# Hybrid encoder layer on eight cores: two weight blocks cast twice, five vectors spread by TensorE, one group of transposes moved

## The diff under test

a_gate and a_lin are no longer stored when they are first loaded. They are read as float32 and cast a second time in the first pass, for the second block of rows, and stored then. The five vectors come in as rows of one partition, at the head of SyncE's queue; six matrix products with a column of ones spread them over the partitions into PSUM, and VectorE copies them to their places ahead of its first normalisation. The transposes of the second block's x move from the middle of the gb products to after the b_out products, with ScalarE's copies of them.

```diff
--- before.py
+++ after.py
@@ -214,6 +214,14 @@
         wsn = ybin32[:, 0:512].rearrange("p (g s) -> p g s", s=128)
         wsTf = ybin32[:, 512:1024].rearrange("p (g s) -> p g s", s=128)
         wdwr = stf
+
+
+        ROWS = [(g_mix, xst[0:1, 0, :]), (b_in[1536:2048], xst[0:1, 1, 0:512]),
+                (ln_v_g, xst[0:1, 1, 512:1024]), (ln_v_b, xst[0:1, 2, 0:512]),
+                (b_s.rearrange("g t -> (g t)"), xst[0:1, 2, 512:1024])]
+        SPREAD = [(xst[0:1, 0, 0:512], gnb[0][:, 0:512]), (xst[0:1, 0, 512:1024], gnb[0][:, 512:1024]),
+                  (ROWS[1][1], bzb[:]), (ROWS[2][1], gvb[:]), (ROWS[3][1], bvb[:]),
+                  (ROWS[4][1], bsb[:].rearrange("p g t -> p (g t)"))]
         def flat16(t):
             return t[:].rearrange("p a b -> p (a b)")
 
@@ -229,7 +237,7 @@
                 d -= n
 
 
-        PSUM_STAGES = ("cst", "wdw", "wsm", "rowsum", "wss", "hist", "state", "xT", "gate", "lin",
+        PSUM_STAGES = ("bc", "cst", "wdw", "wsm", "rowsum", "wss", "hist", "state", "xT", "gate", "lin",
                        "u", "v", "yt", "ga", "sgu", "sa", "gb", "ao", "bo", "wo", "hT2", "fg", "fu",
                        "fo0", "fo1", "conv")
         pe_ = {k: sem("pe_" + k) for k in PSUM_STAGES}
@@ -239,8 +247,7 @@
 
         d_cst = sem("d_cst")
         d_cch = sem("d_cch")
-        d_bz = sem("d_bz")
-        d_bs = sem("d_bs")
+        d_rows = sem("d_rows")
         d_ws = sem("d_ws")
         d_wss = sem("d_wss")
         d_cast = [sem("d_cast%d" % i) for i in range(4)]
@@ -248,7 +255,6 @@
         d_wout = [sem("d_wout%d" % i) for i in range(4)]
         d_xa = sem("d_xa")
         d_xst = sem("d_xst")
-        d_gm = sem("d_g_mix")
         d_xT = sem("d_xT")
         d_x0 = [sem("d_x0_%d" % i) for i in range(5)]
         d_wdw = sem("d_wdw")
@@ -257,7 +263,6 @@
         d_yout = sem("d_yout")
         d_ylast = sem("d_yout_last")
         d_state = sem("d_state")
-        d_cb = sem("d_cb")
         d_gb = sem("d_g_ffn_final")
         d_svo = sem("d_svo")
         c_mem = sem("c_mem")
@@ -297,7 +302,8 @@
 
 
         STATES = [m for m in SEQUENCE if m in (LAST, S)]
-        order = [("xT", m, i) for m, i in tiles(0)]
+        order = [("bc", 0, i) for i in range(6)]
+        order += [("xT", m, i) for m, i in tiles(0)]
         order += [("cst", 0, 0), ("wdw", 0, 0)]
         order += [("gate", m, i) for i in range(4) for m in ITERS[0]]
         order += [("lin", m, i) for m in ITERS[0] for i in range(4)]
@@ -318,12 +324,11 @@
             order += [("sgu", m, i) for m, i in T2]
             order += [("gb", m, i) for i in range(2) for m in M]
             order += [("yt", m, i) for m, i in T2]
-            order += [("gb", m, i) for i in range(2, 4) for m in M]
+            order += [("gb", m, i) for i in range(2, 8) for m in M]
+            order += [("sa", m, i) for m in M for i in range(4)]
+            order += [("bo", m, c) for c in range(8) for m in M]
             if t == 0:
                 order += [("xT", m, i) for m, i in tiles(1)]
-            order += [("gb", m, i) for i in range(4, 8) for m in M]
-            order += [("sa", m, i) for m in M for i in range(4)]
-            order += [("bo", m, c) for c in range(8) for m in M]
             order += [("ao", m, c) for c in range(8) for m in M]
             if more:
                 order += [("gate", m, i) for i in range(4) for m in ITERS[t + 1]]
@@ -419,7 +424,7 @@
                 return min(1, NIT - 1)
             if name in ("fg1", "fg3"):
                 return min(2, NIT - 1)
-            return -1 if name in ("a_gate", "a_lin", "v") else 0
+            return -1 if name == "v" else 0
 
         def cast(g):
             return LOADS[g][0] <= keep_pass(LOADS[g][1])
@@ -616,7 +621,7 @@
                 h = hT[t % 2]
                 for m, i in tiles(t):
                     if m == S:
-                        pe.wait_ge(d_bz, 16)
+                        pe.wait_ge(ev_["bc"], 3)
                     else:
                         pe.wait_ge(s_vb, tcnt(m, i) - (1 if t > 0 else 0))
                     b = take_bank("v", m, i)
@@ -634,6 +639,12 @@
                     for m in ITERS[t]:
                         project("gb", m, c, W, (c % 4) * 128)
 
+            pe.wait_ge(d_rows, 16 * len(ROWS))
+            pe.wait_ge(c_mem, 2)
+            for i, (row, _) in enumerate(SPREAD):
+                b = take_bank("bc", 0, i)
+                pe.matmul(psf(b), lhsT=ones_f[0:1, :], rhs=row, start=True, stop=True).then_inc(
+                    pe_["bc"], 1)
             pe.wait_ge(c_idb, 1)
             for m, i in tiles(0):
                 to_hT("xT", m, i)
@@ -701,9 +712,6 @@
                 gb_groups(t, 0, 2)
                 conv_rows(t)
                 gb_groups(t, 2, 4)
-                if t == 0:
-                    for m, i in tiles(1):
-                        to_hT("xT", m, i)
                 gb_groups(t, 4, 8)
 
                 pe.wait_ge(ev_["yt"], cnt("yt", *tiles(t)[-1]))
@@ -727,6 +735,9 @@
                             ins = pe.matmul(psf(b, width(m)), lhsT=Wb[:, kc, c * 128:(c + 1) * 128],
                                             rhs=ybin[:, kc, cols(m)], start=(kc == 0), stop=(kc == 3))
                         ins.then_inc(pe_["bo"], 1)
+                if t == 0:
+                    for m, i in tiles(1):
+                        to_hT("xT", m, i)
                 Wa = weights(t, "a_out")
                 pe.wait_ge(ev_["sa"], cnt("sa", M[-1], 3))
                 for c in range(8):
@@ -931,7 +942,7 @@
             def v_bias(t):
 
 
-                act.wait_ge(d_bz, 16)
+                act.wait_ge(ev_["bc"], 3)
                 for m, i in tiles(t):
                     if m == S:
                         continue
@@ -948,7 +959,6 @@
 
             act.wait_ge(c_mem, 3)
             act.dma_start(out=wdwr[0:KW, :], in_=w_dw).then_inc(d_wdw, 16)
-            act.dma_start(out=gnb[0][:], in_=g_mix.partition_broadcast(128)).then_inc(d_gm, 16)
             act.wait_ge(c_mem, 5)
             for g in x_groups(0):
                 for m, i in g:
@@ -964,8 +974,6 @@
                 "p (c k) -> p c k", k=128)[:, :, 0:32], func=AF.Copy).then_inc(ev_["wdw"], 1)
             act.wait_ge(ev_["cst"], 1)
             gate_sigmoids(0)
-            act.dma_start(out=gvb[:], in_=ln_v_g.partition_broadcast(128)).then_inc(d_cb, 16)
-            act.dma_start(out=bvb[:], in_=ln_v_b.partition_broadcast(128)).then_inc(d_cb, 16)
             act.wait_ge(ev_["wdw"], 1)
             act.wait_ge(c_idf, 1)
             for d in range(2, 4 * KW, 3):
@@ -1013,11 +1021,7 @@
                     if a + 1 < len(T2):
                         ln_root(1, *T2[a + 1])
                     yc_normal(m, i)
-                gb_sigmoids(t, 2, 4)
-                if t == 0:
-                    for m, i in tiles(1):
-                        from_hT("xT", m, i)
-                gb_sigmoids(t, 4, 8)
+                gb_sigmoids(t, 2, 8)
                 for m in M:
                     for cc in range(4):
                         act.wait_ge(pe_["sa"], cnt("sa", m, cc))
@@ -1025,6 +1029,9 @@
                                        in_=psb(bank("sa", m, cc))[:, half("sa", m, cc)][:, 0:width(m)],
                                        func=AF.Silu, scale=col("ln_a_g", cc),
                                        bias=col("ln_a_b", cc)).then_inc(ev_["sa"], 1)
+                if t == 0:
+                    for m, i in tiles(1):
+                        from_hT("xT", m, i)
                 if t + 1 < NIT:
                     gate_sigmoids(t + 1)
                 if t + 1 == NIT:
@@ -1224,7 +1231,10 @@
             dve.wait_ge(c_idf, 1)
             dve.tensor_copy(out=ident_b[:], in_=ident_f[:]).then_inc(c_idb, 1)
             dve.wait_ge(c_mem, 5)
-            dve.wait_ge(d_gm, 16)
+            for i, (_, spread) in enumerate(SPREAD):
+                dve.wait_ge(pe_["bc"], i + 1)
+                dve.tensor_copy(out=spread, in_=psf(bank("bc", 0, i))).then_inc(ev_["bc"], 1)
+            dve.wait_ge(ev_["bc"], len(SPREAD))
             for g in x_groups(0):
                 x_normal(g)
             dve.wait_ge(ev_["wdw"], 1)
@@ -1238,7 +1248,6 @@
             for m in ITERS[0]:
                 for i in range(4):
                     glu(0, i, [m])
-            dve.wait_ge(d_cb, 16 * 2)
 
             def spatial_rows():
 
@@ -1247,7 +1256,6 @@
                 dve.wait_ge(ev_["wsm"], 1)
                 dve.tensor_copy(out=wsT[:], in_=wsTf[:]).then_inc(l_wsT, 1)
                 dve.wait_ge(pe_["rowsum"], 1)
-                dve.wait_ge(d_bs, 16)
                 b = bank("rowsum", 0, 0)
                 for g in range(4):
                     ins = dve.scalar_tensor_tensor(
@@ -1396,6 +1404,8 @@
 
                 if t > 1:
                     pool.wait_ge(s_htm[0], tcnt(*tiles(t - 1)[-1]))
+                else:
+                    pool.wait_ge(pe_["bc"], len(SPREAD))
```

(6 more changed lines are left out.)

## What the kernel has to compute

```python
def layer(x, conv_hist, g_mix, w_in, b_in, ...):
    h = rmsnorm(x, g_mix)
    z = h @ w_in + b_in                 # 1024 -> 4096: a_lin, a_gate, u, v, g_a, g_b
    glu = a_lin * sigmoid(a_gate)
    yc = depthwise_causal(concat([conv_hist, glu]), w_dw, b_dw)       # 31 taps
    y_a = silu(layernorm(yc, ln_a_g, ln_a_b)) @ w_a_out + b_a_out
    vn = layernorm(v, ln_v_g, ln_v_b)
    y_b = (u * spatial_gating(vn, w_s, b_s)) @ w_b_out               # chunks of 128 rows
    x = x + (sigmoid(g_a) * y_a + sigmoid(g_b) * y_b) @ w_o
    gu = rmsnorm(x, g_ffn) @ w_ffn_in                                # 1024 -> 2 x 2816
    return x + (silu(gu[:, :2816]) * gu[:, 2816:]) @ w_ffn_out       # then a final rmsnorm
```

## Baseline

| what | us |
|---|---|
| timed runs (median of three) | 3457.12 |
| lowest and highest of them | 3401.08, 4022.65 |
| the profiled execution's own time | 3398.06 |
| its span (slowest core; all from 3385.8 to 3396.5) | 3396.5 |
| TensorE busy in it | 3318.9 (98%) |
| VectorE, ScalarE, GpSimd busy | 2449.9, 1180.8, 120.1 |

### Profiler output for the unedited kernel

One profiled execution on the slowest core, in us unless ns is written; L12 is line 12 of the kernel. 1 busy time (PEld: TensorE's weight loads), 2 busy tenths in 40 slices (PEclk: granted clock), 3 DMA queues, 4 the chain that ended last, 5 costly groups with the idle time before them and its releaser, 6 DMA issues.

```text
span 3396.5 us, 51397 instructions; the slowest of 8 cores (3385.8 to 3396.5 us)
## 1 busy us (share of the span) xinstructions
PE 3318.9 (98%) x16664; PEld 1574.1 (46%) x16987; DVE 2449.9 (72%) x4112; ACT 1180.8 (35%) x1936; POOL 120.1 (4%) x185
## 2 busy tenths in 40 slices
PE   6999999999999999999999999999999999999998
PEld 3545444444444444444444444444444444444444
DVE  5267678686877868778686877868687786877742
ACT  5431432414333252332415333241433424233231
POOL 1111010000000000000000000000000000000000
PEclk9999999999999999999999999999999999999999
DMA  9789887666474564646456474654647456464543
GB/s 211 160 170 189 271 171 226 204 169 216 161 234 152 167 212 159 232 149 205 174 167 224 146 233 149 192 191 163 211 162 229 154 167 220 152 204 150 189 146 123
DMA packets 189419, 628.50 MB, mean 185 GB/s; under 512 B 65933, under 2 KB 103877, under 8 KB 135015
## 3 DMA queue, kind: packets, MB, share of 16 engines
q1 hardware_dynamic: 68295, 471.97, 39.9%
q0 software_dynamic: 65200, 137.42, 17.4%
q10 hardware_dynamic: 55664, 15.80, 2.6%
HBM read 586.30 MB, written 64.53 MB: 192 GB/s over the span
## 4 chain that ended last, share of the span: by engine, by line
PE 91%; ACT 3%; DMA 3%; issue 1%; DVE 1%; POOL 0%; DVEq 0%; ACTq 0%; POOLq 0%
PE ps L536 57%; PE ps L816 18%; PE ps L765 6%; PE ps L627 3%; PE ps L736 3%; DMA ring<-w_ffn_in 1%; DMA ring<-w_in 1%; ACT ycsb L1024 1%; ACT RR L864 1%; PE ps L594 1%; PE ps L527 1%; PE ps L727 1%; ACT L1024 1%; PE ps L803 1%; PE ps L696 0%
## 5 line engine op out<-in xcount | busy, mean ns | idle before, releaser
L536 PE MATMUL ps<-hT,ring 128*128 128x512 bf16 (+1 forms) x9616 | 2032.1, 370 | 21.2 <-DMA ring<-w_ffn_in 4.2
L536 PEld LDWEIGHTS ps<-hT,ring 128*128 128x128 bf16 x9792 | 934.6, 98 | 1097.9 <-issue 22.8
L1089 DVE SCALAR_TENSOR_TENSOR acc<-gl,wcol,acc 128x512 f32<-128x512 bf16 x1740 | 1187.0, 742 | 0.0
L816 PE MATMUL ps<-ring,RR 128*128 128x512 bf16 x2710 | 597.8, 379 | 3.4
L864 ACT ACTIVATE RR<-ps 128x512 bf16<-128x512 f32 x374 | 209.1, 579 | 823.5 <-PE ps L536 823.3
L816 PEld LDWEIGHTS ps<-ring,RR 128*128 128x128 bf16 x2772 | 271.2, 98 | 326.8 <-issue 0.3
L1357 DVE TENSOR_TENSOR RR<-ps,RR 128x512 bf16<-128x512 f32 x374 | 245.2, 660 | 239.2 <-PE ps L536 239.1
L844 ACT ACTIVATE junk<-xa 128x1024 bf16<-128x1024 f32 x135 | 142.7, 1057 | 757.8 <-DVE xa L1370 561.5
L864 ACT ACTIVATE RR<-ps,vcol 128x512 bf16<-128x512 f32 x340 | 213.3, 670 | 179.5 <-PE ps L536 179.0
L765 PE MATMUL ps<-ring,hT 128*128 128x512 bf16 x977 | 218.5, 379 | 2.2 <-DVE hT L1316 0.5
L1300 DVE TENSOR_TENSOR hT<-ps,RR 128x512 bf16<-128x512 f32 (+1 forms) x136 | 90.1, 667 | 115.5 <-PE ps L727 115.3
(11 more groups left out here) (126 smaller groups left out, 1739.8 us busy)
## 6 DMA issues: line engine op xcount, KB each, us to landing
ring<-wscr SPq DMA_DIRECT2D x396, 1024.0 KB, 4.9
xst<-xp POOLq DMA_DIRECT2D x15, 2048.0 KB, 24.8
yp<-xa POOLq DMA_DIRECT2D x60, 512.0 KB, 6.6
xa<-xp POOLq DMA_DIRECT2D x15, 2048.0 KB, 14.6
wscr<-ring SPq DMA_DIRECT2D x27, 1024.0 KB, 9.5
ring<-wscr SPq DMA_DIRECT2D x30, 768.0 KB, 4.5
ring<-w_ffn_in POOLq DMA_DIRECT2D x40, 512.0 KB, 14.4
ring<-w_in POOLq DMA_DIRECT2D x16, 512.0 KB, 20.4
```

The source lines that it names most:

```text
L536: ins = pe.matmul(psf(b, width(m)), lhsT=W[:, kc, w0:w0 + 128], rhs=h[:, kc, cols(m)], start=(kc == 0), stop=(kc == 7))
L816: ins = pe.matmul(psf(b), lhsT=RR[:, j, tcol(m, i)], rhs=W[:, kk, :], start=(j == 0), stop=(j == NJ - 1))
L1089: dve.scalar_tensor_tensor(out=ycsb[:, cc, 0:TP] if k == KW - 1 else a, in0=src, scalar=w, in1=a, op0=ALU.mult, op1=ALU.add).then_inc(s_cv ...
```

## Expected

TensorE, busy for 98% of the span, bounds the kernel; 5 to 6 us won at the start, perhaps 1 or 2 more, less 1 to 3 charged, take some 4 us off 3398: 3394 us, 3378 to 3416 in 8 cases of 10.

## Timing with the edit

About level: a run takes 0.26% less time than it did.

The changed kernel takes 3393.07 us (median; lowest 3390.42). Its ratio to the kernel before is 0.9974, with a 95% interval from 0.9965 to 0.9983: some 9 us, or 0.26%, less. (The plain median of before in the same comparison, 3430.61 us, is drawn up by disturbed runs that the ratio leaves out; undisturbed ones lie near 3400 us.) Forecast were 3394 us against a profiled 3398, so 4 us: the direction and the time came true, the size is less than half of what was measured.

What follows compares the result with a forecast made beforehand.

Steps and rivals of the forecast that it cites:

- the term set to nothing: Second block's x transposes, moved from the gb products to behind the b_out products: worth about nothing.
- The start: First pass: v products begin at about 48.5 us instead of 54.2, 5 to 6 us won, perhaps 1 or 2 more.
- The charge: First pass: a block of w_ffn_in must wait for a_lin's store to free its buffer, costing 1 to 3 us.
- The sum: Whole kernel: the few first-pass waits together give some 4 us less than the profiled 3398, so 3394 us.

## Looking back

### Why the prediction had the direction right and the size wrong

**The main cause of the gain was the term set to nothing.** The prediction said that the moved transposes "are worth about nothing". They were worth 4 to 5 us of the 6 to 9 us that the whole change gained: with the move alone the kernel took 0.9986 of its time before (interval 0.9975 to 0.9997), and with only the move taken back out of the changed kernel the mean span of a core rose from 3387.0 to 3390.9 us. The gb products (one of the weight blocks) come in eight groups, and the transposes stood between the fourth and the fifth; the stretch from the third group to the a_out products took 31.95 us before, 27.96 in the changed kernel, 27.70 with the move alone and 32.26 in the changed kernel without the move (medians of eight cores).

**How that goes.** The transposes themselves cost the same in both places, some 2 us of TensorE. But in the old place they were the first work that wanted new PSUM banks while ScalarE was normalising the convolution's rows: TensorE waited 2.2 us for those (`yctm`) and up to 1.8 us more for ScalarE's next sigmoid, and ScalarE had to slip four copies of 0.95 us in between. TensorE was busy for only 2.7 of 5 us there, and then its granted clock fell to the lower of its two levels (1.2 in place of 2.4 GHz): the mean over 140 to 156 us is 0.79 to 0.89 on all eight cores. With the transposes moved, the waits are 1.1 and 0.6 us, and the clock is 1.00 on all eight. On the slowest cores the two waits thus fell from 4.0 to 1.7 us, and a clock of 0.67 and 0.99 over two stretches of 5 us is 1.7 us not granted, a small part of it while TensorE still waited: by this estimate the two account for the 3.9 us by which the stretch is shorter there. The Trainium skill, in "TensorE: Matmul & The Clock Gate", section "What's actually happening", says that the throttled state is the default and that activity releases it; the trace agrees, with 2.71 us busy of 5 ahead of the fall to 0.67. Behind the b_out products ScalarE had nothing to do (it stood idle for 5.9 us until the first transposes were done), and the 32 transposes took 1.95 us without a wait. The prediction gave no reason for its "nothing" and showed no row of this stretch: it didn't ask what TensorE was waiting for there.

**The start: 5 to 6 us forecast, 0.6 measured.** The prediction read that v's cast held up the v products, that spreads and stores ahead of it would go, that the gate products would come 2 us earlier, and that ScalarE's bias would then bind, so that the v products would start 5 to 6 us earlier. v's cast did land earlier (40.3 us against 53.5 on the slowest cores), and the bias did bind. But the v products started 0.1 us later; around that point TensorE's clock was at its lower level for 3.4 us on six of eight cores, where before it was so for 6.8 us or more on six, and the convolution began 0.6 us earlier. Two steps failed. First, the gate products came 2.2 us later (median of the cores), since the spread of the five vectors by TensorE was priced at nothing: its six float32 products start when the rows have landed (6.6 to 10.6 us, by core) and take 10.6 us, VectorE waits for all six copies, and its first step on x moved from 14.8 to 22.2 us in the slowest cores of the two profiles. The cast of a_gate did land earlier (24.3 us against 26.2 there), but x was then the last to come. Second, v's cast was not the only hold: on six of eight cores of the kernel before the trace already names ScalarE's bias as the releaser, and the slowest core, on which the prediction rested, was one of the other two. ScalarE's bias comes behind 41 diagonal matrices, and these behind the gate's sigmoids, so a later gate pushes it back; the two DMA issues which ScalarE no longer makes win part of that back (ScalarE stood idle for 0.99 us behind them on the slowest core of before). So v's earlier cast won little: with a_gate and a_lin cast twice and nothing else changed, the v products came 0.7 us earlier and not 5.

**The charge: 1 to 3 us lost at w_ffn_in forecast, 0.6 won.** The prediction charged for a_lin's store, which a block of w_ffn_in must await. The store ended in time: GpSimd issued the second cast of a_lin at 176.6 us, and the third w_ffn_in block, which takes a_lin's buffer, at 209.5 us against 211.1 before, released by TensorE's products and not by the store. The stretch from the first a_out products to the first w_ffn_in ones was as long as before. The wait of 2.6 us on the slowest core was gone, but another core waited 1.6 us for the same, so the 0.6 may be chance.

**The sum.** By the medians of eight cores: 0.6 us at the start, 3.9 with the move, 0.8 from there to the first w_ffn_out products, 1.7 behind them: 7.0. The prediction took the passes after the second as unchanged; from the third pass's b_out products to the sixteenth's they were 1.15 us shorter on the median core. The forecast of 4 us was near 3393 us only because a start that was priced too high stood in for a move that was priced at nothing.

**What stays open.** Some 2 us of the gain are not the move's. The spreads by TensorE alone and the second cast of a_gate and a_lin alone are worth about that much each, and together no more (the mean span of a core: 3392.8 before, 3390.6, 3391.1, and 3390.9 with both). With only the spreads by TensorE added the first 218 us, up to the w_ffn_in products, were not shorter but 1.1 us longer. That lag was won back in those products, where the traces name w_ffn_in's casts or VectorE on some cores and none on others; it varies from core to core, and one trace of each kernel doesn't settle it. The rest is settled as far as TensorE goes: all three kernels with the spreads are 1.15 us shorter between the third and the sixteenth pass, where TensorE waits 13 times for ScalarE in place of 16. Why VectorE's pauses, which delay ScalarE there, fall elsewhere with the spreads stays open, and so does what the second cast wins alone and why it doesn't add.

### What to carry to other kernels

Work that is moved is worth not its own length but the wait that it makes or meets: look, for each place, at who has to empty the banks or buffers that it needs, and what that engine is doing then. Before a wait is counted as won, ask which releaser comes next and what the change does to its start, and ask it on all cores: the slowest core's trace named a DMA where six of eight named ScalarE. And price a replacement by its path (row, product, copy, all six waited for), not by the bytes that it saves.

### What the runs showed of the hardware

A product of one float32 row of 512 with a column of ones took 1.76 us (12 records in 10.58 us, two to a product): six of them cost more than they won. This is a price at the lower clock. The views print a granted clock of 1.00 there, but on this core, the slowest of the changed kernel, the trace has no record of the clock before 36.0 us, and TensorE's pace tells: its weight loads for bfloat16 products of 512 columns came 0.43 us apart up to then and 0.22 us (36.24, 36.46, 36.67) right after.

```profile
32.64 0.15 PEld L541 LDWEIGHTS ps<-hT,ring 128*128 128x128 bf16 x1 [0.27 <-issue]
33.07 0.15 PEld L541 LDWEIGHTS ps<-hT,ring 128*128 128x128 bf16 x1 [0.28 <-issue]
```

At the higher level a spread product would take half, some 0.9 us (an estimate from these paces). The Trainium skill, in "FP8 and Floating Point Precision", section "TensorE Precision Notes", says that true float32 takes four passes through the array; the trace agrees in the time, with 1.76 us against four times 0.43 us, though its two records to a product don't tell passes apart.

A few microseconds of partly idle TensorE cost twice, though no single wait was over 2 us: on the slowest core of before TensorE was busy for 2.46 of the 6.50 us up to 147.1 us, and the next 3 us of products ran at a clock of 0.50:

```profile
147.10:150.10 3.00, 2.98 (x7) 1.06 (x7) 0.00 (x0) 3.00 (x5) 0.00 (x0) 0.50 0.98 366
```

On three of the eight cores the mean clock over 140 to 156 us was as low as 0.79.

Steps added to one engine's program moved short pauses in it hundreds of microseconds later: in all three kernels that spread the vectors by TensorE, on every core, TensorE lost 1.15 us less to them between the third and the sixteenth pass.
